# Modulation blocks set anew over the steps, and the second layer's step 1 splits set among the copies of h

**Profiler page.** How to read it: one execution, slowest core, us unless ns; L and a number is a source line. 1 busy time by engine, 2 the same in 40 slices (tenths; PEclk the granted TensorE clock), 3 DMA queues, 4 the chain that set the end, 5 groups by cost and what they waited for, 6 DMA issues and landing times.

```text
span 2201.5 us, 32891 instructions
## 1 busy us (share of the span) xinstructions
PE 2122.8 (96%) x13626; PEld 1786.7 (81%) x13626; DVE 1474.0 (67%) x1873; ACT 950.3 (43%) x1326; POOL 201.7 (9%) x386
## 2 busy tenths in 40 slices
PE   5879999999999999999999999999999999999997
PEld 2669878987888878977887878787778989988876
DVE  0355879877765888855796665659786788455554
ACT  2234555553534555546632222223346444444443
POOL 2211110100011111110010000000100001000000
PEclk9989999999999999999999999999999999999999
DMA  9998787789597777778585555555885778322254
GB/s 383 372 324 293 274 312 245 248 274 334 193 319 263 264 270 259 273 274 276 180 306 161 184 169 175 164 162 168 301 295 163 253 245 305 101 68 80 84 185 133
DMA packets 219757, 513.50 MB, mean 233 GB/s; under 512 B 23888, under 2 KB 30240, under 8 KB 217824
## 3 DMA queue, kind: packets, MB, share of 16 engines
q1 hardware_dynamic: 159696, 298.88, 40.2%
q0 software_dynamic: 54576, 202.79, 26.7%
q10 hardware_dynamic: 5344, 9.84, 1.3%
HBM read 503.02 MB, written 8.43 MB: 232 GB/s over the span
## 4 chain that ended last, share of the span: by engine, by line
PE 67%; DVE 7%; DMA 5%; ACT 2%; issue 2%; POOL 0%; DVEq 0%; ACTq 0%
PE ps L799 20%; PE ps L800 19%; PE ps L801 19%; DMA w_raw<-in_w_out 3%; DVE ada_acc L2274 2%; DMA ada_raw<-in_ada_w 2%; PE ps L855 2%; PE ps L1473 1%; DVE wl L2374 1%; DVE wl L2381 1%; PE ps L1210 1%; PE ps L1176 1%; PE ps L1465 1%; PE ps L1456 1%; ACT wh L1577 1%
## 5 line engine op out<-in xcount | busy, mean ns | idle before, releaser
L2381 DVE TENSOR_TENSOR wl<-w_raw,wh 128x1024 fp32r<-128x1024 f32 x280 | 334.7, 1221 | 206.9 <-ACT wh L1577 206.1
L1577 ACT ACTIVATE wh<-w_raw 128x1024 fp32r<-128x1024 f32 x280 | 291.1, 1055 | 361.1 <-PE ps L801 270.7
L1629 ACT ACTIVATE wh<-w_raw 128x1024 fp32r<-128x1024 f32 x220 | 230.9, 1058 | 422.5 <-PE ps L801 363.7
L799 PE MATMUL ps<-hh,wh 128*128 128x256 f32 x1280 | 373.9, 292 | 12.9 <-DVE hl L2442 9.7
L2374 DVE TENSOR_TENSOR wl<-w_raw,wh 128x1024 fp32r<-128x1024 f32 x220 | 266.7, 1221 | 176.1 <-ACT wh L1629 175.8
L800 PE MATMUL ps<-hh,wl 128*128 128x256 f32 x1280 | 363.0, 284 | 0.0
L801 PE MATMUL ps<-hl,wh 128*128 128x256 f32 x1280 | 362.5, 283 | 0.0
L2274 DVE SCALAR_TENSOR_TENSOR ada_acc<-ada_raw,cpad,ada_acc 128x1024 f32<-128x1024 f32 x261 | 327.0, 1280 | 16.0 <-DMA ada_raw<-in_ada_w 14.0
L799 PEld LDWEIGHTS ps<-hh,wh 128*128 128x128 f32 x1280 | 244.9, 191 | 40.8 <-issue 26.1
L799 PE MATMUL ps<-wh,act_hl 128*128 128x512 f32 x640 | 256.1, 400 | 1.3 <-DVE wl L2374 1.2
L800 PE MATMUL ps<-wh,act_hl 128*128 128x512 f32 x640 | 253.3, 396 | 0.0
(11 more groups left out here) (401 smaller groups left out, 3267.7 us busy)
## 6 DMA issues: line engine op xcount, KB each, us to landing
ada_raw<-in_ada_w POOLq DMA_DIRECT2D x272, 512.0 KB, 5.3
w_raw<-in_w_in SPq DMA_DIRECT2D x208, 512.0 KB, 5.5
w_raw<-in_pool_in SPq DMA_DIRECT2D x72, 512.0 KB, 4.7
w_raw<-in_w_out SPq DMA_DIRECT2D x64, 512.0 KB, 6.8
w_raw<-in_mla_in SPq DMA_DIRECT2D x56, 512.0 KB, 5.0
ada_fourth<-in_ada_w POOLq DMA_DIRECT2D x48, 512.0 KB, 6.5
w_raw<-in_pool_out SPq DMA_DIRECT2D x48, 512.0 KB, 5.4
w_raw<-in_mla_out SPq DMA_DIRECT2D x32, 512.0 KB, 4.1
```

What stands on the lines that cost most here:

```text
L799: pe.matmul(dst, ah, bh, start=start, stop=False, skip_group_check=True)
L1577: act.activation(wh[:, g % RING, :], w_raw[:, g % RING, :], ACT.Copy).then_inc(w_hi, 1)
L1629: act.activation(wh[:, r, :], w_raw[:, r, :], ACT.Copy).then_inc(w_hi, 1)
L2381: dve.tensor_tensor(wl[:, g % RING, :], w_raw[:, g % RING, :], wh[:, g % RING, :].bitcast(F32), ALU.subtract).then_inc(w_lo, 1)
```

**Starting point.**

- time before, median of 3: 2194.87 us (2193.42 to 2199.75)
- the profiled execution's own time: 2203.29 us
- its span: 2201.5 us
- PE busy: 2122.8 us (96%)
- DVE busy: 1474.0 us (67%)
- ACT busy: 950.3 us (43%)
- mean granted TensorE clock: 0.989
- DMA: 513.50 MB, mean 233 GB/s

**Task.**

```python
c_act = jax.nn.silu(c)
for l in range(2):
    mod = c_act @ w_ada[l] + b_ada[l]            # 2048 x 6144
    shift, scale, gate = jnp.split(mod, 3, axis=-1)
    h = _rmsnorm(x, norm_g[l]) * (1.0 + scale[:, None, :]) + shift[:, None, :]
    z = h @ w_in[l]                              # 13 pieces of 512
    ...                                          # four mixers
    y = jnp.concatenate([o_fft, o_na, o_ret, o_cv], axis=-1) @ w_out[l]
    x = x + gate[:, None, :] * y
```

**Patch.** The first layer's second modulation piece for TensorE (j = 2) starts at step 4 and not 3; its VectorE piece j = 3 starts at step 25 and not 26. In the second layer, VectorE's piece j = 0 takes two blocks in each of steps 0 to 5, and TensorE's j = 2 is spread otherwise over steps 2 to 8. The totals stay. The second layer's splits of step 1 (four `his` and four `lo`) move from behind the copies of h to between and right behind them.

```diff
-EARLY_STEPS = [RING, 1]
+EARLY_STEPS = [RING, 2]
...
 ADA_DVE = [{**spread(0, 0, [1] * 8 + [2, 1, 2, 1, 2]), **spread(1, 13, [1, 2, 1, 2, 2, 2] + [1] * 6),
-            **spread(3, 26, [2, 1, 3, 2, 3, 2, 3])},
-           {**spread(0, 0, [1] * 2 + [2] * 5 + [1, 2, 1]), **spread(1, 10, [1] * 14 + [2])}]
-ADA_PE = [{**spread(2, 3, [1, 1, 2, 2, 2, 2, 3, 3]), **spread(4, 12, [4] + [3] * 4), **spread(5, 19, [2] * 8)},
-          {**spread(2, 2, [1, 2, 2, 2, 3, 3, 3]), **spread(3, 11, [3] * 4 + [2] * 2), **spread(4, 18, [3] * 2 + [2] * 5),
+            **spread(3, 25, [2, 2, 1, 3, 2, 2, 2, 2])},
+           {**spread(0, 0, [2] * 6 + [1] * 4), **spread(1, 10, [1] * 14 + [2])}]
+ADA_PE = [{**spread(2, 4, [1, 2, 2, 2, 3, 3, 3]), **spread(4, 12, [4] + [3] * 4), **spread(5, 19, [2] * 8)},
+          {**spread(2, 2, [2, 2, 2, 2, 2, 3, 3]), **spread(3, 11, [3] * 4 + [2] * 2), **spread(4, 18, [3] * 2 + [2] * 5),
            **spread(5, 26, [3, 4, 1, 2, 3, 3])}]
...
                     h_his(l, 0, 2)
                     his(0, base, l * STEPS, (3,))
-                    h_his(l, 2, 8)
+                    h_his(l, 2, 4)
+                    his(1, base, l * STEPS, (0,))
+                    h_his(l, 4, 6)
+                    his(1, base, l * STEPS, (1,))
+                    h_his(l, 6, 8)
+                    his(1, base, l * STEPS, (2, 3))
...
-                    h_of_layer(l, 0, 8, lambda n: lo(0, 3, base) if n == 2 else None)
+                    h_of_layer(l, 0, 8, lambda n: {2: lambda: lo(0, 3, base), 5: lambda: lo(1, 0, base),
+                                                   7: lambda: lo(1, 1, base)}.get(n, lambda: None)())
+                    for i in (2, 3):
+                        lo(1, i, base)
```

**Effect.** Change in run time: -0.26%.

| | before | after |
|---|---|---|
| time, median of 18 runs | 2195.02 us (2191.64 to 2205.31) | 2190.38 us (2186.91 to 2194.87) |
| ratio after to before | | 0.9974, interval 0.9966 to 0.9982 |
| span of the profiled execution | 2201.5 us | 2187.1 us |
| PE busy | 2122.8 us (96%) | 2117.7 us (97%) |
| DVE busy | 1474.0 us | 1473.0 us |

By the ratio the change is 5.7 us faster (4.0 to 7.5), and the medians themselves differ by 4.6 us; 13 us had been forecast. The two spans differ by 14.4 us, much more than the times: the profiled execution of before, at 2203.29 us, was 8 us slower than its own kernel's median. Whatever is read from that one pair must therefore be compared with other traces before it is believed; the traces of the experiments serve for that, since each leaves most of the kernel as it was.

A forecast was written before the change was run, and what follows sets the result against it. TensorE, busy for 96% of the span, was taken to bound the kernel. Idle gaps, slow clock and late splits made a ceiling of 19.6 us; less a third, 6.6 us, this left 13 us: 2182 us, range 2173 to 2191 us.

The forecast's parts named there:

- ceiling of 19.6 us: Whole kernel: most the change could win, 5.0 + 2.5 + 2.4 + 5.8 + 3.9 us of waits and slow clock.
- TensorE's first modulation block, taken one step later: First layer, step 4 instead of 3: block should have landed, saving 5.03 us idle and some 2.3 us of slow clock.
- the move of VectorE's piece j = 3 to step 25: First layer's end: two of the last DVE blocks moved into step 25 relieve the output projection, late splits costing 3.9 us.
- The splits among the copies of h: Second layer, step 1: first split done between the copies, saving TensorE's 2.54 us wait and some 1.7 us of slow clock.
- The late block near 660 us: Second layer: more blocks consumed in steps 0 and 1 saves a 2.37 us wait and some 1.8 us of slow clock.
- The discount of a third: Whole kernel: 6.6 us taken back for full DMA from 136.5 to 150 us, denser blocks and longer VectorE queue.
- the first layer's step 8: Five blocks asked from four buffers; in the slower case (about 2202 us, slower 0.05) new waits of 4 to 6 us.
- VectorE's four blocks ahead of the second layer's step 2: About 4.6 us of blocks before step 2's splits; in the slower case (about 2202 us) new waits of 4 to 6 us.

**Why the prediction was wrong in size.**

The direction was right, and the size was not: 13 us forecast, 5.7 us measured (4.0 to 7.5; the medians differ by 4.6 us). The measured 2190.38 us still lies just inside the stated range of 2173 to 2191 us, but a gain of 0.26% is the outcome that had been given a chance of 0.17, within 0.3%.

The main cause: the two parts of the change in the first layer came to nothing. They had been counted at 7.3 and 3.9 us of a ceiling of 19.6 us, of which a third was then taken back. Made alone, the one (TensorE's piece j = 2 from step 4) was 2.0 us faster, from 4.2 us faster to 0.2 us slower, and the other (VectorE's piece j = 3 from step 25) 2.4 us slower, from 0.2 us faster to 5.3 us slower; both intervals leave out what was counted, with or without the third. The two parts in the second layer, counted at 8.4 us, brought 4.4 us (splits, 2.0 to 6.8) and 2.2 us (lists, from 5.1 us faster to 0.7 us slower).

**The first step that failed: TensorE's first modulation block, taken one step later, was to save a wait of 5.0 us and 2.3 us of slow clock.** The block had landed, and the wait of 5.03 us went. But TensorE now came to slot 21 (weights, counted from 0) at 150.6 us instead of 159.8 us, 1.6 us of which the trace of the kernel after was ahead already at slot 12. In the kernel before, VectorE had finished that slot's split at 153.7 us, only 6.1 us before TensorE came, and the weights did not come sooner. They were issued at 138.9 us in the kernel before, with 1256 KB of table ahead of them in SyncE's queue, and ScalarE began on them at 151.4 us; in the kernel after they were issued at 137.3 us, and ScalarE began on them at 151.55 us. TensorE waited 3.4 us for the split in the kernel after, 3.5 us with this part alone and 4.6 us with the whole change except the move of j = 3, and the granted clock was 0.83 from 150 to 160 us. With the table's load moved behind slot 27 that wait disappeared: slot 21's weights were in use 8.7 us after their issue and not 14.3 us. From 141 to 145 us of the kernel after, SyncE's queue moved 1.18 MB, most of it table, and no packet of weights, so it is the table's place in the queue that held them. Little was gained by it even so: waits of 1.0 and 0.9 us for blocks came instead, and the stretch from slot 12 to 52 became 1.1 us shorter, 141.89 us against 143.02 us. The Trainium skill, DMA: Bandwidth & Descriptors, section Queues, rings and completion order, says that on each DMA engine the descriptors of one issuing engine's ring are consumed in ring order; the traces agree, slot 21's load, issued 0.8 us behind the table's, being used 14.3 us after its issue when the table stands ahead and 8.7 us after it when it does not.

**The second step that failed: the move of VectorE's piece j = 3 to step 25 was to relieve the output projection, counted at 3.9 us.** Two things were wrong. The 3.9 us were read from one trace; five traces with the same list show 0 to 4.4 us of such waits, and the projection's 28 slots take 81.9 to 89.1 us in them, 83.6 to 86.6 us in the three with the move. And the price of the move was not looked for: in step 25 the two blocks (0.75 and 1.28 us) stand in VectorE's order ahead of `yl`, the split of the Fourier result. TensorE waits 1.6 us for it in every trace with this part and in none without, and the eight slots there take 31.85 to 32.17 us instead of 30.14 to 30.16 us. The whole change without this part was 10.3 us faster than before (6.4 to 14.5) where the whole is 5.7 us faster (4.0 to 7.5), which points the same way and does not settle it.

**The splits among the copies of h, counted at 2.5 us of wait and 1.7 us of slow clock.** Right in mechanism: the wait is gone in every trace that has this part, and made alone it was 4.4 us faster (2.0 to 6.8). That this meets the 4.2 us counted is partly luck. The slow clock is not steady: in two other traces the same wait of 2.5 us stands and the granted clock behind it stays 1.00.

**The late block near 660 us, counted at 2.4 us of wait and 1.8 us of slow clock.** Right in mechanism: TensorE's waits for blocks from 620 to 700 us fell from between 1.8 and 2.9 us in the traces with the old lists to at most 0.8 us. Made alone it was 2.2 us faster (5.1 faster to 0.7 slower), half of what was counted, but with an interval that includes both; alone, the extra block in step 0 also lengthened the wait ahead of step 1 from 2.54 to 3.88 us.

**The discount of a third.** It named the full DMA engines rightly, and that an earlier TensorE meets its weights sooner than they land, but by a share, without following the queue to slot 21. It put its weight as well on the first layer's step 8, with five blocks from four buffers, and on VectorE's four blocks ahead of the second layer's step 2. Neither made a wait in the kernel after: TensorE waits for nothing from 170 to 215 us, and from 570 to 700 us for 0.66 and 0.3 us in all. Nothing in it stood for the wait for `yl`.

**The trace itself.** The sum came from one execution at 2203.29 us of a kernel whose median is 2195 us; its stretch from the first layer's last step through the second layer's step 12 took 202.55 us, against 199.80 and 200.04 us in two other traces with the same code there, the two in which the 2.5 us wait cost no clock. Of the 14.4 us between the two profiled spans some 8 us are this, not the change.

**What to carry to other kernels.**

When a wait near the start of a DMA-bound stretch is taken away, follow the next loads in the same queue to the slot that TensorE reaches earlier: the gain is bounded by how much earlier that slot's weights can land, and one large load that nobody needs yet, put ahead of it, pins them. When work is moved on an engine that is in order, read what that engine does in the step it is moved to, not only what it leaves. And before summing gaps of 1 to 3 us from one profile, check that execution's time against the kernel's median; where the same code is in several traces, only gaps that are in all of them are worth a term.

**What the runs showed of the hardware.**

A stretch with full DMA engines varied from execution to execution far more than one without: in five traces with the same list there, the 28 slots of the output projection took 81.85 to 89.13 us (DMA share 1.01 from 470 to 500 us of the kernel before), and the eight slots just before them 30.14 to 30.16 us (0.62 from 450 to 465 us). The long ones are those in which TensorE waited more for late splits, 89.13 us with 4.4 us of waits and 81.85 us with none.

Within SyncE's queue a large load held up the smaller one behind it: from 141 to 145 us of the kernel after, SyncE's queue filled the DMA engines with the 1256 KB table, and no packet of the 512 KB of weights issued 0.8 us behind it moved.

A wait of 2 to 5 us can also cost clock, and need not. Right behind the 2.54 us wait of the kernel before, the clock is at the lower of its two levels, 1.2 GHz. The row gives the stretch and its length, the busy time of PE, PEld, DVE, ACT and POOL, the clock, the DMA share and GB/s:

```profile
592.00:595.00 3.00, 2.99 (x14) 3.00 (x15) 3.00 (x3) 0.94 (x1) 0.00 (x0) 0.50 0.83 222
```

It was so behind the 3.37 us wait of the kernel after too (0.83 as the mean from 150 to 160 us), but in two other traces the clock stayed at 1.00, 2.4 GHz, behind waits of 2.54 and 2.55 us in the same place. The Trainium skill, TensorE: Matmul & The Clock Gate, section What's actually happening, names these two levels and says that activity releases the throttle; the traces agree on the levels, and 0.83 over the 10 us from 590 us became 1.00 once the 2.54 us wait was gone.
